# Gate and up projections of a two-layer decoder step in seven half-size products instead of eight (Strassen)

**Profile.** How to read it: one execution, slowest core, us unless ns; L and a number is a source line. 1 busy time by engine, 2 the same in 40 slices (tenths; PEclk the granted TensorE clock), 3 DMA queues, 4 the chain that set the end, 5 groups by cost and what they waited for, 6 DMA issues and landing times.

```text
span 2366.4 us, 49391 instructions
## 1 busy us (share of the span) xinstructions
PE 2311.0 (98%) x19071; PEld 2197.7 (93%) x19071; DVE 1031.7 (44%) x1894; ACT 743.1 (31%) x1113; POOL 947.7 (40%) x507
## 2 busy tenths in 40 slices
PE   7999999999999999999999999999999999999998
PEld 7999999889766999999999999997997589999998
DVE  5323323689363432332442323345965525233234
ACT  4222222532453422122342221235226424212223
POOL 3433434355504344343443443423752045334342
PEclk9999999999998999999999999999999999999999
DMA  4433323223677232232323332322328852233231
GB/s 138 118 92 104 101 83 96 60 62 95 219 267 229 60 107 80 80 106 69 109 79 87 106 93 80 106 65 56 81 82 291 265 164 83 71 96 97 71 97 56
DMA packets 329081, 260.38 MB, mean 110 GB/s; under 512 B 30966, under 2 KB 282608, under 8 KB 328944
## 3 DMA queue, kind: packets, MB, share of 16 engines
q1 hardware_dynamic: 326654, 253.55, 36.0%
q0 software_dynamic: 1920, 4.59, 0.5%
q10 hardware_dynamic: 386, 0.58, 0.1%
HBM read 249.88 MB, written 8.85 MB: 109 GB/s over the span
## 4 chain that ended last, share of the span: by engine, by line
PE 90%; DVE 6%; ACT 2%; POOL 2%; issue 1%; DMA 0%; SPq 0%; POOLq 0%; DVEq 0%; ACTq 0%
PE ps L1448 79%; PE ps L1749 2%; PE ps L1808 1%; PE ps L1850 1%; PE ps L1769 1%; DVE work_p L1247 1%; PE ps L1839 1%; DVE top L1243 1%; DVE work_s L1247 1%; PE ps L1831 1%; DVE best L1243 1%; PE ps L1611 1%; DVE probs L1370 0%; PE ps L1624 0%; DMA yst<-in_x_prompt 0%
## 5 line engine op out<-in xcount | busy, mean ns | idle before, releaser
L902 POOL TENSOR_TENSOR w_lo<-raw,w_hi 128x1024 fp32r<-128x1024 f32 (+1 forms) x336 | 807.7, 2417 | 1294.5 <-ACT w_hi L585 1289.5
L1448 PE MATMUL ps<-h_hi,w_hi 128*128 128x272 f32 x3872 | 795.6, 289 | 15.5 <-POOL w_lo L902 8.7
L1448 PE MATMUL ps<-h_lo,w_hi 128*128 128x272 f32 x3872 | 790.5, 288 | 0.8 <-DVE cat L1344 0.8
L1448 PE MATMUL ps<-h_hi,w_lo 128*128 128x272 f32 x3744 | 776.7, 289 | 0.0
L1448 PEld LDWEIGHTS ps<-h_hi,w_hi 128*128 128x128 f32 x3872 | 606.5, 189 | 24.3 <-issue 15.5
L1448 PEld LDWEIGHTS ps<-h_lo,w_hi 128*128 128x128 f32 x3872 | 606.3, 189 | 2.6 <-DVE h_hi L1374 1.7
L1448 PEld LDWEIGHTS ps<-h_hi,w_lo 128*128 128x128 f32 x3744 | 586.7, 190 | 0.0
L585 ACT ACTIVATE w_hi<-raw 128x1024 fp32r<-128x1024 f32 (+1 forms) x336 | 338.1, 1032 | 263.3 <-DMA raw<-in_ffn_gate 175.5
L1134 DVE SCALAR_TENSOR_TENSOR xT<-ps,xT 128x544 f32<-128x544 f32 x352 | 251.0, 722 | 176.3 <-PE ps L1448 175.4
L635 ACT ACTIVATE silu<-silu 128x544 f32<-128x544 f32 x88 | 58.0, 660 | 760.7 <-DVE silu L1122 760.7
L1448 PE MATMUL ps<-act_hi,w_lo 128*128 128x272 f32 x1408 | 291.5, 288 | 0.0
(11 more groups left out here) (242 smaller groups left out, 1586.4 us busy)
## 6 DMA issues: line engine op xcount, KB each, us to landing
raw<-in_ffn_gate SPq DMA_DIRECT2D x88, 512.0 KB, 3.8
raw<-in_ffn_up SPq DMA_DIRECT2D x88, 512.0 KB, 3.8
raw<-in_ffn_down SPq DMA_DIRECT2D x88, 512.0 KB, 3.6
kp<-in_cache_k SPq DMA_DIRECT2D x128, 256.0 KB, 3.7
vp<-in_cache_v SPq DMA_DIRECT2D x128, 256.0 KB, 4.6
raw<-in_w_in SPq DMA_DIRECT2D x48, 512.0 KB, 3.7
raw<-in_w_o SPq DMA_DIRECT2D x16, 512.0 KB, 5.4
kipages<-in_cache_kidx SPq DMA_DIRECT2D x128, 32.0 KB, 1.8
```

Source lines behind the costliest of these rows:

```text
L902: pool.tensor_tensor(w_lo[:, c % 6, 0:n], raw[:, c % 3, 0:n], w_hi[:, c % 6, 0:n].bitcast(F32), ALU.subtract).then_inc(units_split, 1)
L1448: ins = pe.matmul(out[:, hf, :], w, x[:, HT * hf:HT * (hf + 1)], start=first and w is w0 and x is xh, stop=last and w is w1)
```

**Timings so far.**

| what | value |
|---|---|
| time, median of 3 runs | 2368.66 us (2365.98 to 2370.03) |
| span of the profiled execution | 2366.4 us |
| PE busy | 2311.0 us (98%) |
| DVE busy | 1031.7 us (44%) |
| POOL busy | 947.7 us (40%) |
| ACT busy | 743.1 us (31%) |
| chain that ended last | PE 90%, DVE 6%, ACT 2%, POOL 2% |
| of the chain, on L1448 (the three-pass matmuls) | 79% |
| granted TensorE clock | 9 tenths or more in all of 40 slices |
| HBM read | 249.88 MB |

**Reference program.**

```python
D_MODEL = 1024; D_FF = 2816          # 11 blocks of 256 columns
# 512 prompt tokens + 8*4 new tokens = 544 tokens in all
def _swiglu(h, wg, wu, wd):
    return (jax.nn.silu(h @ wg) * (h @ wu)) @ wd

for l in range(DEPTH):               # DEPTH = 2
    x = x + 0.5 * _swiglu(_rmsnorm(x, norm_ffn1[l]), ffn1_gate[l], ffn1_up[l], ffn1_down[l])
    x = x + _mix(_rmsnorm(x, norm_mix[l]), w_in[l], ..., w_o[l])
    x = x + 0.5 * _swiglu(_rmsnorm(x, norm_ffn2[l]), ffn2_gate[l], ffn2_up[l], ffn2_down[l])
```

**Modification.** For blocks 1 to 10 of each net, the 256 columns and the 1024 inputs of gate, and likewise of up, are halved, as are the 544 tokens, and the product is made by the seven-product scheme. Four of the seven weight operands of each are sums or differences of weight quarters; block 0 and all down products are as before. TensorE runs 14 products of 12 matmuls for gate and up of a block instead of four tiles of 48. VectorE makes eight sums of 128 x 512 per block (`weight_sums`), the low parts of three of the sums (`sum_lo`), and puts products together in twelve operations (`combined`); it also makes sums of the token halves once per net. ScalarE makes all high parts, copies product 6 out of PSUM, and writes one partial sum back into PSUM per projection. GpSimd makes 15 low parts of 128 x 512 per block. Raw slots become five: two for gate, two for up, one for down rows. Index pages and some small tiles move to other places in SBUF.

```diff
+ORDER = ('g6', 'g1', 'g7', 'g5', 'g2', 'u6', 'g3', 'g4', 'u7', 'u1', 'u5', 'u2', 'u3', 'u4')
+STEP_N = FB - 1
+T_STEP = len(ORDER) + KC
...
# TensorE
+                def strassen(name, j, odd):
...
+                    if name == 'g6':
+                        pe.wait_ge(gr_done, s0 + 2 * j + 2)
+                        pe.wait_ge(x_updates, xb + 8 * j - 2)
...
+                    for k in range(4):
...
+                        for n_, (w, b) in enumerate(((w_hi, bh), (w_hi, bl), (w_lo, bh))):
+                            ins = pe.matmul(part(bank), half(w, odd, n)[:, P * k:P * (k + 1)], b, start=which in '1567' and k == 0 and n_ == 0,
+                                            stop=k == 3 and n_ == 2, skip_group_check=which in '234')
+                    ins.then_inc(tiles, 1)
...
-                    for p in range(4):
-                        up_tile(j + 1, j, 4 + p, p)
-                    down(j, j, 8, buf)
+                    for name in ORDER:
+                        strassen(name, j, odd)
+                    pe.wait_ge(lo_pool, lp + LP_FIRST + LP_STEP * j + LP_AT[17])
+                    down(j, odd, lambda w, m, c: half(w, odd, 14 + 2 * m + c // 4)[:, P * (c % 4):P * (c % 4) + P])
...
# GpSimd
+                def step(j, odd, last=False):
+                    sum_lo(j, odd, 5)
+                    raw_lo(j, odd, 9, 2, 0)
+                    raw_lo(j, odd, 11, 2, 1)
+                    sum_lo(j, odd, 8)
+                    sum_lo(j, odd, 10)
+                    for n, slot, part_ in ((12, 3, 0), (13, 3, 1), (14, 4, 0), (15, 4, 1), (16, 4, 0), (17, 4, 1)):
+                        raw_lo(j, odd, n, slot, part_)
...
+                    for n, slot, part_ in ((1, 0, 0), (4, 0, 1), (6, 1, 0), (7, 1, 1)):
+                        raw_lo(j + 1, 1 - odd, n, slot, part_)
...
# VectorE
+                def weight_sums(j, odd, free, first, sums):
+                    a11, a12, a21, a22 = (raws[first + q // 2][:, 512 * (q % 2):512 * (q % 2) + 512] for q in range(4))
...
+                    dve.tensor_tensor(s1, a21, a22, ALU.add).then_inc(sums, 1)
+                    dve.wait_ge(sums, n0 + 1)
+                    dve.tensor_tensor(s2, s1, a11, ALU.subtract).then_inc(sums, 1)
+                    dve.tensor_tensor(s3, a11, a21, ALU.subtract).then_inc(sums, 1)
+                    dve.wait_ge(sums, n0 + 3)
+                    dve.tensor_tensor(a21, a12, s2, ALU.subtract).then_inc(sums, 1)
...
+                    dve.wait_ge(tiles, tb + 11)
+                    dve.wait_ge(act_ready, s0 + 2 * j + 2)
+                    combined(8, gated[:, 1, tok2], u_tmp[:, 1, :], part(5), ALU.add, 7)
+                    combined(9, part(5), u_tmp[:, 0, :], part(5), ALU.add, 8)
+                    if not last:
+                        weight_sums(j + 1, nxt, tb + 10, 0, gate_sums)
+                    dve.wait_ge(tiles, tb + 13)
+                    combined(10, pair(2), pair(2), halves(rms[:, :]), ALU.mult)
+                    dve.wait_ge(silu_done, s0 + 2 * i + 2)
+                    combined(11, part(7), gated[:, 1, tok2], silu[:, 1, tok2], ALU.mult, 9)
+                    dve.wait_ge(comb, c0 + 10)
+                    dve.tensor_tensor(halves(gated[:, 0, :]), pair(2), halves(silu[:, 0, :]), ALU.mult).then_inc(gu_done, 1)
+                    dve.wait_ge(tiles, tb + 14)
+                    combined(12, part(6), part(6), silu[:, 1, tok1], ALU.mult, 11)
+                    dve.wait_ge(comb, c0 + 12)
+                    dve.tensor_tensor(halves(gated[:, 1, :]), pair(3), halves(rms[:, :]), ALU.mult).then_inc(gu_done, 1)
+                    if not last:
+                        sum_lo(j + 1, nxt, 0, gate_sums)
                     for c in range(KC):
-                        add_chunk(j, t0 + 12 * j + 9, c)
...
+                        add_chunk(j, tb + 15, c)
+                        if c < 2:
+                            act_low(i, nxt, c)
+                        if c == 2 and not last:
+                            sum_lo(j + 1, nxt, 2, gate_sums, 1024)
+                        if c == 4 and not last:
+                            weight_sums(j + 1, nxt, tb + 18, 2, up_sums)
```

More of the change, by code:

```diff
@@ L315, in trunk, with half @@
         pair = lambda p, rows=P, n=HT: ps[0:rows, 2 * p:2 * p + 2, 0:n]
+        part = lambda bank: ps[:, bank, 0:HT]
+        def half(w, odd, n, width=512):
+            at_ = ((2 if odd else 8) + n) % 12
+            return w[:, at_ // 2, 512 * (at_ % 2):512 * (at_ % 2) + width]
         gain = lambda l, ph, c: vecs[:, l * 32 + 8 * ph + c:l * 32 + 8 * ph + c + 1]
         lvec = lambda l, off: vecs[:, l * 32 + off:l * 32 + off + 1]
-        loaded = [sem(f"raw_loaded{r}") for r in range(RAW_SLOTS)]
+        loaded = [sem(f"raw_loaded{r}") for r in range(5)]
+        hi_done, lo_pool, lo_dve = sem("ffn_hi_done"), sem("ffn_lo_by_pool"), sem("ffn_lo_by_dve")
+        gate_sums, up_sums, comb = sem("gate_weight_sums"), sem("up_weight_sums"), sem("products_combined")
+        scaled = sem("input_scaled")
+        p6_out, u3_in = sem("product6_in_sbuf"), sem("u3_in_psum")
+        t_sums, t_hi_done, t_lo_pool, t_lo_dve = sem("token_sums"), sem("token_sum_hi"), sem("token_sum_lo_pool"), sem("token_sum_lo_dve")
+        t4_sums, t4_hi_done, t4_ready = sem("token_sum4"), sem("token_sum4_hi"), sem("token_sum4_ready")
         units_hi = sem("units_hi")
@@ L421, in ffn @@
             def ffn(l, f):
-                ph = 2 * f
+                lp = (2 * l + f) * LP_FFN
                 gate, up = (a[f'ffn{f + 1}_{n}'].rearrange("l (k p) f -> l p k f", p=P) for n in ('gate', 'up'))
                 down = a[f'ffn{f + 1}_down']
[L426 to L439, removed]
-                        index_pages(l, j, range(0, NPG // 2))
+                def columns(slot, w, i, m):
+                    sp.dma_start(raws[slot].rearrange("p (k n) -> p k n", k=KC),
+                                 w[l, :, :, i * 256 + m * P:i * 256 + (m + 1) * P]).then_inc(loaded[slot], 16)
@@ new lines, in rows @@
+                def rows(i, m):
+                    sp.dma_start(raws[4], down[l, i * 256 + m * P:i * 256 + (m + 1) * P, :]).then_inc(loaded[4], 16)
+                for c in range(4):
+                    if f and c < 3:
+                        hold(sp, "sp", units_split, unit0(l) + 34 + c)
+                    elif f:
+                        hold(sp, "sp", tiles, T(l, 'WO0'))
+                    elif l:
+                        hold(sp, "sp", lo_pool, lp - LP_FFN + LP_FIRST + LP_STEP * (STEP_N - 1) + LP_AT[(7, 7, 13, 13)[c]])
+                    columns(c, (gate, up)[c // 2], 0, c % 2)
@@ new lines, in ffn @@
+                if l and not f:
+                    hold(sp, "sp", lo_pool, lp)
+                rows(0, 0)
+                for c in range(4):
+                    if c % 2 == 0:
+                        hold(sp, "sp", lo_pool, lp + c + 2)
+                    columns(c, (gate, up)[c // 2], 1, c % 2)
+                for j in range(STEP_N):
+                    at0 = lp + LP_FIRST + LP_STEP * j
+                    if j + 1 < STEP_N:
+                        hold(sp, "sp", lo_pool, at0 + LP_AT[7])
+                        columns(0, gate, j + 2, 0)
+                        columns(1, gate, j + 2, 1)
+                    if f == 0 and j < DB:
+                        if j == 0:
+                            hold(sp, "sp", tiles, tile0(l, 0) + 1)
+                            if l:
+                                hold(sp, "sp", out_v[0], l * 48)
+                                hold(sp, "sp", out_v[1], l * 32)
+                        index_pages(l, j, range(0, NPG // 2))
+                    if j + 1 < STEP_N:
+                        hold(sp, "sp", lo_pool, at0 + LP_AT[13])
+                        columns(2, up, j + 2, 0)
+                        columns(3, up, j + 2, 1)
+                    hold(sp, "sp", lo_pool, at0 + LP_AT[15])
+                    rows(j, 1)
+                    if f == 0 and j < DB:
@@ L449, in ffn @@
-                down_rows(FB - 1, 0, U_FFN - 2)
+                    hold(sp, "sp", lo_pool, at0 + LP_AT[17])
+                    rows(j + 1, 0)
+                hold(sp, "sp", lo_pool, lp + LP_FFN - 1)
+                rows(FB - 1, 1)
             def x_rows(t):
@@ new lines, in raw_high, with sum_high @@
+                def raw_high(odd, n, slot, part_, free, loads):
+                    act.wait_ge(tiles, free)
+                    act.wait_ge(loaded[slot], ffn_loads(l, f, slot) + 16 * loads)
+                    act.activation(half(w_hi, odd, n), raws[slot][:, 512 * part_:512 * part_ + 512], ACT.Copy).then_inc(hi_done, 1)
+                def sum_high(odd, n, sums, count, free, width=512, src=None):
+                    act.wait_ge(tiles, free)
+                    act.wait_ge(sums, count)
+                    act.activation(half(w_hi, odd, n, width), half(w_sum, odd, n, width) if src is None else src, ACT.Copy).then_inc(hi_done, 1)
@@ new lines, in product6, with u3_back @@
```

(124 more changed lines are left out.)

368 lines of the change are left out of this document (226 added, 142 removed).

**Estimate beforehand.** TensorE was taken to bound the kernel where the change acts: 2368.7 us, less 120 for matmuls removed, plus 100 for stalls behind VectorE and 4 for net starts, gives 2353 us, between 2318 and 2392 us.

**Effect.** Change in run time: +2.3%.

The changed kernel takes 2421.8 us (median of 4 runs, 2421.46 to 2423.53) where the kernel before takes 2367.32 us on the same chip. The ratio is 1.0229, with a 95% interval of 1.0214 to 1.0243: slower by 2.3%, about 54 us. The forecast was 2353 us, faster, and between 2318 and 2392 us.

A forecast was written before the change was run, and what follows sets the result against it.

The forecast's parts named there:

- 960 matmuls off TensorE: In 40 steps, 24 matmuls fewer each at 0.125 us, all on the path: 120 us saved.
- the step would then be held by VectorE: In 36 of 40 steps, g6 waits for VectorE to empty chunk 5: 2.3 to 3.3 us, say 2.8; +100 us.
- VectorE's chain from product u5 to chunk 5: VectorE's queued work within a step: 18.8 to 19.8 us, against 16.5 us of TensorE's products and chunks.
- extra token sums and scaled copies: Added work at the start of each net: perhaps 1 us each, +4 us.
- The forecast's way to a slower kernel: GpSimd stretches VectorE's SBUF-only operations to 1.4 times, up sums too: stall some 3.9 us, 2393 us; slower given 0.29.
- the other sums: Four gate sums after u5 in VectorE's step, put at 4.0 us; an operation takes 1.04 us while GpSimd works.

**Why the prediction was wrong.**

**What was right.** The forecast said that the scheme takes 960 matmuls off TensorE, worth 120 us. The trace has 960 fewer, worth 117 us. It said that the step would then be held by VectorE, which makes eight weight sums in each step in front of the eviction of chunk 5 that TensorE needs for its next product, with 2.8 us lost in each of 36 steps, 100 us. The trace gives 96 us, 2.7 us a step. With the step sums narrowed to 8 columns the kernel took 2328.0 us, 94 us less, and each step fell to the 33.13 us of its matmuls.

**Where luck helped.** The wait itself is 59.5 us, 1.7 us a step as a mean and not 2.8: VectorE's chain from product u5 to chunk 5 was put at 18.8 to 19.8 us and measured 18.8 us in one step and 17.8 us in the next. The rest of the 96 us is what the forecast did not have: in 15 of the 36 steps the granted clock fell to 0.50 behind the wait, at 1.5 us each, some 23 us, and some 14 us more lie around the waits. So the size of this term came out by two errors that cancelled.

**The step that failed.** The forecast gave the start of each net 1 us, 4 us in all, for "extra token sums and scaled copies". It cost 76 us: 28 us in block 0 and the way to it, 48 us in the gate and up part of the first step. With 76 in the place of 4 the forecast's own sum is 2353 + 72 = 2425 us, beside 2421.8 measured. Nothing else in the sum was off by more than 5 us.

**Why the start costs that much.** At a net's start nothing is ahead of TensorE: VectorE makes token sums, gate sums, their low parts, the reciprocal of the norm, block 0's scaling, up sums and one more token sum, all in one queue with 31.6 us of almost unbroken work at the second net (815.0 to 846.6 us), and the first combination of products comes behind it all, and behind 3.1 us of ScalarE's high parts. In the kernel before, VectorE is busy for 40 of 100 us there and TensorE throughout. In the changed kernel TensorE waits twice (14.4 us in the four nets for the norm's root, 28.2 us for the first combination), and at the second net the clock falls during each wait: 0.80 to 0.86 as the mean of the four 10 us stretches. The place of the root in ScalarE's queue explains at most some 8 us: with the root moved ahead its 14.4 us of waits became 14.3 us of waits for a low part that VectorE makes, and the kernel took 2415.34 us. VectorE's sums are a cause: with the token sums narrowed, which took 5.5 us off VectorE at each of the four starts, it took 2400.51 us, 21 us less. With all sums narrowed, at the starts and in the steps, it took 2289.03 us, and the starts' 76 us fell to 39. So about half of the 76 us is shown to be VectorE's sums. The other half stays without them, and its cause was not isolated.

**The main cause of the slower kernel.** The weight and token sums are work of VectorE in series with TensorE. Leaving them out but for 8 columns turns 2421.8 us into 2289.03 us, 133 us (130 by the ratios, since the two ran on different chips), more than the 117 us that the seven products save. By the phases of TensorE 94 us of it belong to the steps and 37 us to the starts.

**The contention with GpSimd.** The forecast's way to a slower kernel was that GpSimd stretches all of VectorE's SBUF-only operations, for 2393 us. Stretching happened, 1.67 us for a sum of 0.69 us in the step shown, but the up sums ran at 0.68 to 0.69 us because GpSimd waits for them, and the forecast had priced the other sums with it. So this was not what made the kernel slower than forecast. It may still carry the step's wait: in the step shown it lengthened four operations of the chain by 3.0 us, where TensorE waited 2.15 us, and in the next one three by 2.0 us (1.47 for 0.68, 1.42 for 0.69, 1.17 for 0.71), where TensorE waited 1.41 us. An estimate from these rows is that the same sums with GpSimd at rest would leave no wait for chunk 5 (18.8 less 3.0 us is 15.8 us, under the 16.5 us that TensorE needs). No run shows it.

**This reordering is no way out.** With the up sums moved behind the last chunk, the 59.5 us of waits for chunk 5 became 61.4 us of waits before u4, the last half-size product of a step, by a chain of GpSimd's low parts, the transfer of down rows into the one raw slot and ScalarE's queue, and the kernel took 2418.83 us, no clear difference.

**What stays open.** With all sums narrowed the kernel still is about 40 us above the 2248 us that the time before less 117 us would give; its trace shows 11.2 us of waits for the first combination, 10.9 us for ScalarE's write into PSUM and 4.6 us for a low part at the starts. Its starts take 31 us too much in the first steps and 8 us on the way to them. How that divides between these waits, the lower clock and the narrowed operations themselves wasn't taken apart. ScalarE is a rival that no run tested: it copies product 6 behind five high parts, for 3.1 us at each of the four starts, and four of them belong to weights that only later products use.

**What to carry to other kernels.**

A scheme that trades matmuls for elementwise sums must be priced twice: in the steady step, by the chain of the busiest helper engine between two points where TensorE needs it, and at each start of the loop, where the whole preparation lies in few queues in front of the first products. List the start's operations in queue order and add them up, as you would for the step; an average per-net allowance hides them. When a wait goes away by a reordering, look at which chain has nearly the same length, because the wait may only change its name.

**What the runs showed of the hardware.**

- A short wait can be dearer than its length, but not each time. Of 19 waits of TensorE of 2.08 to 2.16 us, 15 were followed by matmuls at a granted clock of 0.50, and the phase lasted 22.7 us instead of 21.2; 4 were not. After 14 waits of 0.68 to 1.46 us the clock stayed at 1.00.
- VectorE's two-input SBUF operation of 512 columns took 0.67 to 0.69 us in all 260 weight sums with GpSimd at rest, and 1.2 to 1.8 us in 57 of the 60 that met one of its tensor operations, up to a factor of over two; the kernel before had shown 1.04 for 0.73 us at 544 columns. One of 32 elements a partition, 8 columns of each of four tiles, took 2.36 us beside GpSimd.
- A half-size product, whose weight changes with every matmul, ran at 0.126 us a matmul (21.13 us for 168), and the full-size one, which uses a weight for two, at 0.125 us (24.05 us for 192). Both profiles have a weight load for every matmul (18111 and 19071).
